# Compact recurrent state, attention work on GpSimd, rope summed in PSUM, search in two parts

## The diff under test

The state becomes compact, 64 columns for each head with no zero half; VectorE adds the sums once per step, and its decays move to GpSimd (`next_state`). GpSimd also takes the attention's norm factor, the rope's products, the token shift of the own tokens, the scaling of the probabilities, and the bonus operands; its level masks stay between them. The rope's two products are summed by TensorE in PSUM, and ScalarE copies them. The state's products contract over 64 rows and not 128, and are left out for g = 0. The gate's products leave the levels of g = 4 and stand beside the two matmuls of the group norm; one weight tile's load now waits for them, one other starts earlier. The search reads the scores in PSUM, and first finds each half's 8 best keys and the 8 best pairs of those, writes 8 index columns, and then the other 8; the gathers wait for 8 columns at a time.

```diff
-        PCM, SP_, BD = (words(1024 * i, 1024, P, buf=xT) for i in range(3))
+        state_now, state_sum = (words(2048 + 512 * i, 512, HD, buf=xT) for i in range(2))
...
-        held = words(9664, 1024, P)
+        held = words(9664, 512, HD)
+        kept_decay, held_decay = (words(32688 + 16 * i, 16, 2) for i in range(2))
...
+            load_tile(6)
...
-            sp.wait_ge(att_pe, AFTER_PE["gate"])
-            load_tile(KD + 3)
...
             sp.wait_ge(x_ready, 50)
             load_tile(KD + 4)
             sp.wait_ge(u_ready, 5)
             load_tile(KD + 5)
+            sp.wait_ge(att_pe, AFTER_PE["gate"])
+            load_tile(KD + 3)
...
+                    S_.activation(qa, qa, ACT.Copy, scale=gq8)
+                    S_.activation(ka, ka, ACT.Copy, scale=col("k_norm2"))
...
+                    S_.activation(r_y, r_s, ACT.Square).then_inc(qk_act, 1)
...
+                if (g, l) == (1, 0):
+                    act.wait_ge(att_pe, AFTER_PE["turned"])
+                    S_.activation(qa, ps[:, 6, 0:T].rearrange("p (c t) -> p c t", t=TO), ACT.Copy)
+                    S_.activation(ka, ps[:, 7, :].rearrange("p (c t) -> p c t", t=T), ACT.Copy).then_inc(qk_act, 1)
...
-                act.wait_ge(own_pe, OWN_PE[f"scores{h}"])
-                S_.activation(s1[:, 2 * h:2 * h + 2], ps[:, 6 + h, 0:T].rearrange("p (l n) -> p l n", n=P), ACT.Copy).then_inc(own_act, 1)
...
+            def rope_parts():
+                pool.wait_ge(qk_act, QK_ACT["root_squared"])
+                link(G_.tensor_tensor(r_y, r_y, r_m, ALU.mult))
+                link(G_.tensor_scalar(r_y, r_y, -0.5, 1.5, ALU.mult, ALU.add))
+                link(G_.tensor_tensor(r_y, r_y, r_s, ALU.mult))
+                G_.tensor_tensor(flat(qa), flat(qa), r_y[:, 0:256], ALU.mult)
+                link(G_.tensor_tensor(flat(ka), flat(ka), r_y[:, 256:768], ALU.mult))
+                pool.wait_ge(rope_in, 16)
+                G_.tensor_tensor(qcos, qa, cosQ.unsqueeze(1).to_broadcast([P, 8, TO]), ALU.mult)
+                G_.tensor_tensor(qsin, qa, sinQ.unsqueeze(1).to_broadcast([P, 8, TO]), ALU.mult)
+                G_.tensor_tensor(kcos, ka, cosT.unsqueeze(1).to_broadcast([P, 2, T]), ALU.mult)
+                G_.tensor_tensor(ksin, ka, sinT.unsqueeze(1).to_broadcast([P, 2, T]), ALU.mult).then_inc(att_pool, 1)
+            def probabilities():
+                pool.wait_ge(att_dve, AFTER_DVE["sums"])
+                G_.tensor_tensor(PRo.rearrange("p (n a) k -> p n a k", a=2), PRo.rearrange("p (n a) k -> p n a k", a=2),
+                                 g_den.unsqueeze(2).unsqueeze(3).to_broadcast([P, 4, 2, P]), ALU.mult).then_inc(att_pool, 1)
+            def next_state(g):
+                pool.wait_ge(dl_used, g)
+                if g == 1:
+                    G_.tensor_tensor(held, state_sum, spread_decay(held_decay[:, :, 0]), ALU.mult)
+                    G_.tensor_tensor(state_now, state_sum, spread_decay(kept_decay[:, :, 0]), ALU.mult).then_inc(bd_done, 1)
+                else:
+                    link(G_.tensor_tensor(state_now, state_sum, spread_decay(kept_decay[:, :, 1]), ALU.mult))
+                    link(G_.tensor_tensor(state_now, state_now, held, ALU.add))
+                    G_.tensor_tensor(held, state_sum, spread_decay(held_decay[:, :, 1]), ALU.mult).then_inc(bd_done, 1)
+            level_masks(0)
+            rope_parts()
+            level_masks(1)
+            own_receptance()
+            probabilities()
+            level_masks(2)
+            next_state(1)
+            own_keys_and_values()
+            level_masks(3)
+            next_state(2)
+            pool.wait_ge(att_dve, AFTER_DVE["bonus_scaled"])
+            G_.tensor_tensor(bonus_gate, bv, per_channel(PCOL["lnx_b"], 8), ALU.add).then_inc(att_pool, 1)
+            level_masks(4)
...
-                if e in (0, SLOTS):
-                    pool.wait_ge(slots_ready, 1 + e // SLOTS)
+                if e % 16 == 0:
+                    pool.wait_ge(slots_ready, 1 + e // 16)
...
-            def decay_spread(g):
-                if g == 0:
-                    v.wait_ge(own_turned, 2)
-                    V.memset(BD, 0.0).then_inc(bd0, 1)
-                    v.wait_ge(bd0, 1)
-                else:
-                    v.wait_ge(bd_done, g)
-                V.tensor_tensor(PCM, PC[:, :, ORDER[g]].unsqueeze(2).to_broadcast([P, 8, P]), blockones.unsqueeze(1).to_broadcast([P, 8, P]), ALU.mult).then_inc(pcm_done, 1)
-            def decayed_state(g):
-                v.wait_ge(pcm_done, g + 1)
-                V.tensor_tensor(SP_, BD, PCM, ALU.mult).then_inc(sp_done, 1)
...
-            def state_sum(g):
-                v.wait_ge(dl_used, 2 * g + 2)
+            def take_state_sums(g):
+                v.wait_ge(dl_ready, g + 1)
+                sums = ps[:, 2, :].rearrange("p (c t) -> p c t", t=HD)
                 if g == 0:
-                    V.tensor_tensor(BD, SP_, PCM, ALU.add).then_inc(bd_done, 1)
+                    V.tensor_tensor(state_now, sums, PC[:, :, ORDER[0]].unsqueeze(2).to_broadcast([P, 8, HD]), ALU.mult).then_inc(bd_done, 1)
                 else:
-                    link(V.tensor_tensor(PCM, SP_, PCM, ALU.add))
-            def state_kept(g):
-                if g == 1:
-                    V.tensor_scalar(held, PCM, unswapped, None, ALU.mult)
-                    V.tensor_scalar(BD, PCM, swapped, None, ALU.mult).then_inc(bd_done, 1)
-                    v.wait_ge(bd_done, 2)
-                if g == 2:
-                    link(V.scalar_tensor_tensor(BD, PCM, swapped, held, ALU.mult, ALU.add))
-                    V.tensor_scalar(held, PCM, unswapped, None, ALU.mult).then_inc(bd_done, 1)
+                    v.wait_ge(bd_done, g)
+                    V.tensor_tensor(state_sum, sums, state_now, ALU.add).then_inc(dl_used, 1)
...
-                    v.wait_ge(sp_done, g + 1)
-                    for j in range(2):
-                        v.wait_ge(dl_ready, 2 * g + j + 1)
-                        V.tensor_tensor(PCM[:, 4 * j:4 * j + 4], ps[:, 2 + j, :].rearrange("p (c t) -> p c t", t=P), PCM[:, 4 * j:4 * j + 4], ALU.mult).then_inc(dl_used, 1)
...
+            v.wait_ge(att_pe, AFTER_PE["gate"])
+            product = ps[:, 7, 0:T].rearrange("p (c t) -> p c t", t=TO)
+            V.tensor_tensor(gain_gate, product, per_channel("lnx_w", 8, TO), ALU.mult)
             link(V.tensor_tensor(flat(yr), flat(yr), r_y[:, 0:256], ALU.mult))
+            v.wait_ge(att_pool, AFTER_POOL["bonus_gate"])
+            V.tensor_tensor(bonus_gate, bonus_gate, product, ALU.mult).then_inc(att_dve, 1)
+            link(V.tensor_tensor(yr, yr, gain_gate, ALU.mult))
             v.wait_ge(att_dve, AFTER_DVE["gates"])
-            link(V.tensor_tensor(yr, yr, gain_gate, ALU.mult))
             V.tensor_tensor(yo[:, 0:8], yr, bonus_gate, ALU.add).then_inc(yo_rwkv, 1)
...
+            def first_keys(h):
                 halves_of = (2 * h, 2 * h + 1)
-                v.wait_ge(own_act, OWN_ACT[f"scores{h}"])
+                v.wait_ge(own_pe, OWN_PE[f"scores{h}"])
                 for l in halves_of:
-                    ins = V.max(topv[:, l, 0:8], s1[:, l])
+                    ins = V.max(topv[:, l, 0:8], score(l))
                 link(ins)
                 for l in halves_of:
-                    V.max_index(topi[:, l, 0:8], topv[:, l, 0:8], s1[:, l])
-                    ins = V.match_replace(s2[:, l], topv[:, l, 0:8], s1[:, l], LOWEST)
+                    V.max_index(topi[:, l, 0:8], topv[:, l, 0:8], score(l))
+                sums = cand2[:, h, 0:64]
+                link(V.tensor_tensor(sums.rearrange("p (a b) -> p a b", a=8), topv[:, 2 * h, 0:8].unsqueeze(2).to_broadcast([P, 8, 8]),
+                                     topv[:, 2 * h + 1, 0:8].unsqueeze(1).to_broadcast([P, 8, 8]), ALU.add))
+                V.tensor_copy(topif[:, 2 * h:2 * h + 2, 0:8], topi[:, 2 * h:2 * h + 2, 0:8])
+                link(V.max(best[:, h, 0:8], sums))
+                link(V.max_index(bi[:, h, 0:8], best[:, h, 0:8], sums))
...
+            def experts(h, part):
+                width = 8 * (part + 1)
+                at = slice(8 * part, 8 * part + 8)
+                V.tensor_single_scalar(ab[:, 0, h, at], bi[:, h, at], 3 + part, ALU.logical_shift_right)
+                link(V.tensor_single_scalar(ab[:, 1, h, at], bi[:, h, at], width - 1, ALU.bitwise_and))
+                link(V.tensor_copy(abf[:, :, h, at], ab[:, :, h, at]))
+                one_hot, picked = big1[:, :, 0:8, 0:width], big2[:, :, 0:8, 0:width]
+                shape = [P, 2, 8, width]
+                link(V.tensor_tensor(one_hot, abf[:, :, h, at].unsqueeze(3).to_broadcast(shape), iota[:, 0:width].unsqueeze(1).unsqueeze(1).to_broadcast(shape), ALU.is_equal))
+                link(V.tensor_tensor(picked, one_hot, topif[:, 2 * h:2 * h + 2, 0:width].unsqueeze(2).to_broadcast(shape), ALU.mult))
+                link(V.reduce_sum(keys12[:, :, at], picked, AX))
```

(124 more changed lines are left out.)

120 lines of the change are left out of this document (34 added, 86 removed).

## The program it belongs to

```python
def step(state, inp):                      # rwkv7_bidir, both directions
    r_t, w_t, k_t, v_t, kk_t, ka_t = inp
    sa = jnp.einsum('dbhij,dbhj->dbhi', state, -kk_t)
    state = (state * w_t[..., None, :] + sa[..., :, None] * ka_t[..., None, :]
             + v_t[..., :, None] * k_t[..., None, :])
    return state, jnp.einsum('dbhij,dbhj->dbhi', state, r_t)
...
y = ((y - mu) * lax.rsqrt(var + GN_EPS)).reshape(B, S, RWKV_W) * lnx_w + lnx_b
bonus = jnp.sum(r * k_mean * r_k, axis=-1, keepdims=True) * v
y_rwkv = (y + bonus.reshape(B, S, RWKV_W)) * g          # g = sigmoid(gl) @ g2
...
q = axial_rope(rmsnorm(q, q_norm_w), tabs) * HEAD_DIM ** -0.5      # axial_gqa
k = axial_rope(rmsnorm(k, k_norm_w), tabs)
p = jax.nn.softmax(jnp.einsum('bqkgd,bskd->bkgqs', q, k), axis=-1)
...
s = jnp.einsum('thpc,hpnc->thpn', (hf @ w_pq).reshape(T, 8, 2, 128), sub_keys)   # peer_ffn
s1, i1 = lax.top_k(s[:, :, 0], 16)
s2, i2 = lax.top_k(s[:, :, 1], 16)
cand = (s1[..., :, None] + s2[..., None, :]).reshape(T, 8, 256)
best, ci = lax.top_k(cand, 16)
expert = take(i1, ci // 16) * 128 + take(i2, ci % 16)
gate = softmax(best)
out = sum over the 128 chosen: gelu(h . u_tab[expert]) * gate * v_tab[expert]
```

## The kernel as it stood

| | us |
|---|---|
| time, median of 3 (lowest, highest) | 1643.21 (1641.18, 1644.49) |
| profiled execution, its own time | 1643.97 |
| its span, slowest core | 1642.2 |
| spans of the 8 cores | 1624.5 to 1642.2 |
| PE, DVE, ACT, POOL busy in the span | 1436.7, 940.5, 658.6, 155.0 |
| chain that ended last: PE, DMA, DVE, POOL | 77%, 10%, 8%, 1% |
| recurrence (g = 0 to 4) | about 1217 to 1388 of the span |
| group norm to first scores | about 1388 to 1425 |
| search of the first group of heads | 1425 to 1434 |
| gathers, from first issue | 1435 to the end |

### One profiled run, no edit

The page is one execution under the profiler, slowest core; times in us unless marked ns, Lnnn a source line. Parts: engine busy times, 40 slices in busy tenths (PEclk is TensorE's granted clock), DMA queues, the critical chain, the costliest instruction groups (busy, mean ns, idle before and its releaser), DMA issues.

```text
span 1642.2 us, 32621 instructions; the slowest of 8 cores (1624.5 to 1642.2 us)
## 1 busy us (share of the span) xinstructions
PE 1436.7 (87%) x14270; PEld 1194.0 (73%) x14270; DVE 940.5 (57%) x1374; ACT 658.6 (40%) x918; POOL 155.0 (9%) x157
## 2 busy tenths in 40 slices
PE   7999999999999999999999999999997878713223
PEld 6888888888888888888888888877686767300000
DVE  4556687666556556555545545667776643344443
ACT  4444654445555555544444444466432322200000
POOL 0000000220000000000000000000011111034332
PEclk9999999999999999999999999999998997855555
DMA  7976665777777777676679886866860265699997
GB/s 207 255 200 180 167 173 147 214 201 197 201 206 200 200 205 197 202 205 203 198 212 281 245 248 203 269 199 192 271 221 8 93 205 191 222 327 338 336 338 304
DMA packets 83375, 355.55 MB, mean 217 GB/s; under 512 B 9248, under 2 KB 9632, under 8 KB 70560
## 3 DMA queue, kind: packets, MB, share of 16 engines
q1 hardware_dynamic: 72720, 282.12, 58.3%
q0 software_dynamic: 9216, 67.11, 11.8%
q10 hardware_dynamic: 1296, 4.21, 0.9%
HBM read 353.15 MB, written 0.26 MB: 215 GB/s over the span
## 4 chain that ended last, share of the span: by engine, by line
PE 77%; DMA 10%; DVE 8%; issue 2%; ACT 2%; POOL 1%; SPq 0%; POOLq 0%; ACTq 0%; DVEq 0%
PE ps L1609 21%; PE ps L1611 21%; PE ps L1610 21%; DMA arena<-in_u_tab,arena 6%; DMA arena<-in_v_tab,arena 3%; PE ps L1932 2%; PE ps L1858 2%; DMA wring<-in_w_in 1%; DVE arena L1533 1%; DVE sring L873 1%; POOL arena L856 1%; PE ps L1607 1%; DVE arena L1413 1%; PE ps L2063 1%; PE ps L1717 1%
## 5 line engine op out<-in xcount | busy, mean ns | idle before, releaser
L873 DVE TENSOR_TENSOR sring<-wring,sring 128x1024 bf16<-128x1024 f32 x418 | 510.7, 1227 | 458.8 <-ACT sring L531 458.3
L531 ACT ACTIVATE sring<-wring 128x1024 bf16<-128x1024 f32 x418 | 438.0, 1052 | 389.3 <-PE ps L1611 359.8
L1609 PE MATMUL ps<-hbuf,sring 128*128 128x256 bf16 x2064 | 562.9, 273 | 4.0 <-DVE aux L1224 2.5
L1610 PE MATMUL ps<-hbuf,sring 128*128 128x256 bf16 x2064 | 562.6, 273 | 0.0
L1611 PE MATMUL ps<-hbuf,sring 128*128 128x256 bf16 x2064 | 562.6, 273 | 0.0
L1609 PE MATMUL ps<-arena,sring 128*128 128x256 bf16 x1280 | 348.9, 273 | 0.0
L1610 PE MATMUL ps<-arena,sring 128*128 128x256 bf16 x1280 | 348.9, 273 | 0.0
L1611 PE MATMUL ps<-arena,sring 128*128 128x256 bf16 x1280 | 348.9, 273 | 0.0
L1609 PEld LDWEIGHTS ps<-hbuf,sring 128*128 128x128 bf16 x2064 | 201.9, 98 | 44.9 <-issue 13.8
L1610 PEld LDWEIGHTS ps<-hbuf,sring 128*128 128x128 bf16 x2064 | 202.0, 98 | 23.4
L1611 PEld LDWEIGHTS ps<-hbuf,sring 128*128 128x128 bf16 x2064 | 201.9, 98 | 23.4
(11 more groups left out here) (409 smaller groups left out, 1162.1 us busy)
## 6 DMA issues: line engine op xcount, KB each, us to landing
wring<-in_w_in SPq DMA_DIRECT2D x136, 512.0 KB, 5.1
wring<-in_mlp_in SPq DMA_DIRECT2D x128, 512.0 KB, 4.6
wring<-in_mlp_out SPq DMA_DIRECT2D x128, 512.0 KB, 4.6
arena<-in_w_narrow SPq DMA_DIRECT2D x36, 512.0 KB, 7.3
wring<-in_w_out SPq DMA_DIRECT2D x32, 512.0 KB, 4.8
arena<-in_w_tail SPq DMA_DIRECT2D x11, 1024.0 KB, 7.5
wring<-in_w_tail SPq DMA_DIRECT2D x6, 1024.0 KB, 9.6
hbuf<-in_w_tail SPq DMA_DIRECT2D x6, 1024.0 KB, 10.2
```

The costliest lines, as they stand in the source:

```text
L531: S_.activation(sv[:, n % RING, 0], wv[:, n % RING], ACT.Copy).then_inc(hi_done, 1)
L873: V.tensor_tensor(sv[:, n % RING, 1], wv[:, n % RING], sv[:, n % RING, 0], ALU.subtract).then_inc(lo_done, 1)
L1609: mm(out, sv[:, b % RING, 0, k], hi(kt)[:, at], start=first, stop=False)
L1610: mm(out, sv[:, b % RING, 0, k], lo(kt)[:, at], start=False, stop=False)
```

## Expected

It took the gathers as bound by DMA bytes, the recurrence by TensorE with waits, and g = 4's levels by TensorE. Search 5, recurrence 6.5 and gate 1 made about 12 us less: 1631 us, range 1622 to 1641.

## Measured

The edit saved 1.1% of the run time.

The kernel after the change takes 1625.47 us by the median of its four executions, against 1642.99 us by the median of four before. The ratio is 0.9885 (95% interval 0.9868 to 0.9902). Run again for the experiments, on chip 0, the same kernel had a ratio of 0.9905 (0.9878 to 0.9932). The first four experiments ran on chip 7, the last one on chip 0.

What follows compares the result with a forecast made beforehand.

Steps and rivals of the forecast that it cites:

- The search: Between scores and gathers: 9.2 us search shrinks to 4 us; gathers start about 5 us earlier, the end moves along.
- The recurrence: Recurrence steps: VectorE loses about a third of its work in g = 0 to 2; 6 to 7 us less.
- 1.5 per step: Recurrence: of the 7.3 us in which TensorE is idle in g = 1, 1.5 us come back per step.
- 2 us for smaller products: Recurrence: about 2 us in all for fewer state products and the shorter hand-over.
- the idle term: Recurrence: the part of the gain from TensorE's idle time, taken as 1.5 us per step.
- The sum: Recurrence: 1.5 us per step of TensorE idle time plus about 2 us in all, giving 6 to 7 us.
- GpSimd has room: Recurrence: GpSimd, busy 6.3 of 35 us, can take the moved work at about twice VectorE's time for each.
- The gate: g = 4 and norm: 5 to 6 us come back, 4 to 5 are lost again; worth about 1 us.
- The gain: g = 4: four times 1.84 us of gate products leave its levels; 5 to 6 us come back.
- The loss: Norm at clock 0.50: two times 3.7 us of gate products don't fit waits of about 1.5 and 3; 4 to 5 us lost.
- the predicted 1 us: g = 4 and norm together: the gate's move is worth about 1 us net.
- The late tile loads: Ahead of the gathers: three tile loads start later, and the 11 idle us of DMA can hold them.

Runs made afterwards that it cites:

- The first four experiments: Kernel after with one part put back each: gate's products between levels 0.9867; search in one part 0.9914; attention on VectorE 0.9874; state as 128x128 blocks 0.9870.
- the last one: Kernel after run again unchanged, 1620.15 us (0.9905), and kernel after with state blocks and attention's work both back on VectorE, 1629.77 us (0.9959).

## Review

### Why the time came out in the range, and which steps were mis-sized

The main cause of the 17.5 us is in steps g = 0 to 3 of the recurrence, where TensorE waited for side jobs on VectorE. They fell from 138.8 to 125.6 us. With the state's blocks and the attention's work both put back on VectorE they took 138.7 us again, on a chip where the kernel after had 125.3, and the kernel took 9.6 us longer (1629.77 and 1620.15 us).

- The search: predicted that the gathers start about 5 us earlier and the end moves with them. Right: 5.4 us, from 10.1 to 4.7 us. With the search put back in one part the gathers kept their length (209.0 us) and the kernel had a median of 1627.1 us, where kernels with another part put back had 1621.6 to 1622.8 on the same chip.
- The recurrence: predicted 6 to 7 us, "1.5 per step" of TensorE's idle time and 2 us for smaller products. The mechanism was right and the size was half: 13.2 us. Most of what was missing is in the idle term. TensorE's idle time fell by 2.7, 3.3 and 2.4 us in g = 0, 1, 2 (from 7.1, 7.3 and 4.7), 8.4 us and not 4.5. The 1.5 was an estimate and came from no wait in the trace, while two of the waits in g = 0, of 1.99 and 3.34 us on the slowest core, stood behind jobs that the change moves off VectorE or drops.
- The other part is TensorE's own time. Its busy time in g = 0 fell by 4.3 us, from 28.0 to 23.7. The state's products took 5.8 us there before and 2.4 after; at a granted clock of 1.00 the same products took 4.2 us (in g = 2, before) and 2.3 (in g = 0 after, on two cores). So 1.9 us are fewer and smaller products, and about 1.6 the clock. The products of the levels, the same in both kernels, went from 13.0 to 11.8 us (11.6 at a clock of 1.00), the clock again. The sum charged idle time, but not the half clock that came with it, some 2.5 us in g = 0. The clock fell behind the first of the two waits on five of eight cores and inside the second on three. With only the state put back the mean clock of g = 0 was 0.87, with only the attention 0.94, as after, and with both 0.79: most of the loss goes with the state's blocks.
- What the sum also missed is that two loads met. By the traces the steps took 127.8 us with only the attention put back, 132.4 with only the state, 138.7 with both: 2.2 and 6.8 us alone and 13.1 together. The last is less sure than it looks: by the times both together were worth 9.6 us, close to the sum of the two.
- GpSimd has room: right. It was busy 24.4 us in these steps before and 50.3 after, out of 125.6, and took 1.81 us for a product of 768 columns that VectorE does in 0.96. No level mask came late: in g = 0 to 3 of all profiles no wait of TensorE, VectorE or ScalarE that GpSimd ended was longer than 0.18 us.
- The gate: predicted 5 to 6 us back from g = 4, 4 to 5 lost in the norm. Measured 3.7 and 2.6 us, net 1.1; in the other execution of the kernel after, on chip 0, the two stretches together took 33.2 us where the kernel before had 35.8 in its profile, net 2.6. With the products put back the two stretches took 35.8 us, as before. Both terms were oversized. The gain was read on the slowest core where its clock was 0.50: a quarter of the products, 8 records, was priced at 1.84 us; even on that core two of the four quarters took 1.08 us, and on core 1 all four did. The loss was read in the same way, and 16 records take 1.87 us in place of 3.46 on a core at a higher clock; and more of the products fitted into the norm's waits than was allowed for. The cores with the shortest norm went from 9.5 to 10.3 us and those with the longest from 12.0 to 13.9; that the median rose by 2.6 is because more cores had the lower clock. That the net came out near the predicted 1 us is luck: two errors of like size cancelled.
- The late tile loads: predicted to fit into DMA's 11 idle us. Wrong in the step, though no cost was found. The shorter search left a hole of 4.7 us, the last load landed behind the first gather's issue on six of eight cores, and the first gather landed 10.5 us behind its issue and not 6.8. With the search put back in one part the loads landed ahead of the first gather on five of six cores, and the gathers' stretch was 209.0 us, no shorter than in the other kernels on that chip (208.4 to 209.2).
- Not predicted: the gathers' stretch was 206.7 us before and 210.5 after. It is 208.0 to 209.2 us in all kernels built on the change, with the gate put back, with the search in one part, and with both loads back on VectorE. So neither the late tile loads nor the search's second half in front of the first products is shown to make it, and the kernel before was profiled only once, ahead of the experiments. This stays open; the kernel after had 210.5 in one execution and 208.4 in another, on chip 0, so some 2 us may be the chip's or the execution's.

That the time fell inside the range, 1622 to 1641 us, owes something to luck too: without the 3.8 us by which the gathers grew, it would have been near 1621.7.

A quarter of the gate's product before the change, timeline of TensorE on core 1:

```profile
1354.67 1.08 PE L1845 MATMUL ps<-arena 128*128 128x32 f32 x8
```

Half of the gate's product after the change, on core 0 and on core 2, timeline of TensorE:

```profile
1370.88 3.46 PE L2030 MATMUL ps<-arena 128*128 128x32 f32 x16
```

```profile
1368.95 1.87 PE L2030 MATMUL ps<-arena 128*128 128x32 f32 x16
```

### What to carry to other kernels

Where a chain of small products hops between engines, look for the place where side jobs stand ahead of the instruction that the next engine waits for. In this kernel, by the traces, moving one of two such jobs away gave 6.3 to 10.9 us, and the other one then 2.2 to 6.8. Size such a term from the waits in the trace and not by a flat amount per step: the flat 1.5 us here were 2.4 to 3.3. Before a row is used as a price, look at the granted clock of its window, and read it on several cores: 8 records of one product took 1.84 us at clock 0.50 and 1.08 at full clock. Work that ends in indices for gathers is best cut so that the first few indices leave early, when the gathers are bound by bytes: here 5.4 us, of which 4.3 to 5.5 us were seen in the time. Check then what else still uses DMA at that moment.

### What was not expected of the hardware

VectorE instructions with both inputs in SBUF took longer while GpSimd worked on SBUF. By form, VectorE in g = 0 to 3, lines of the kernel after, core 0 (busy, mean ns):

```profile
L1420 DVE TENSOR_TENSOR arena<-arena,ps 128x256 f32<-128x256 f32 x40 | 16.5, 419 | 7.4 <-PE ps L1947 6.6
...
L1377 DVE TENSOR_TENSOR arena<-arena,xT 128x512 f32<-128x512 f32 x9 | 7.0, 814 | 0.1
L1405 DVE TENSOR_TENSOR arena<-arena 128x512 f32<-128x512 f32 x5 | 6.4, 1286 | 0.0
```

The same three had means of 417, 686 and 889 ns before. The one with an input in PSUM is unchanged; the level mask (L1377) and the first subtraction of a step (L1405), both from SBUF, grew. (The 889 ns and the 1286 hold one subtraction more, that of g = 4, which took 1.70 us before and 1.42 after on this core. Those of g = 1 to 3 took 0.68 to 0.69 us before and 1.43 to 1.45 after.) The timelines of core 0 at the start of g = 1, VectorE and then GpSimd, show them beside each other:

```profile
1241.60 2.44 DVE L1377 TENSOR_TENSOR arena<-arena,xT 128x512 f32<-128x512 f32 x2
1243.96 0.68 DVE L1390 TENSOR_TENSOR xT<-ps,arena 128x512 f32<-128x512 f32 x1
1244.56 1.43 DVE L1405 TENSOR_TENSOR arena<-arena 128x512 f32<-128x512 f32 x1
```

```profile
1240.54 1.27 POOL L887 TENSOR_TENSOR aux<-arena 128x512 f32<-128x512 f32 x1
1241.77 1.72 POOL L888 TENSOR_TENSOR aux<-arena 128x512 f32<-128x512 f32 x1
1244.18 4.17 POOL L866 TENSOR_TENSOR arena<-arena,xT 128x512 f32<-128x512 f32 x3 [0.69 <-DVE arena L1377]
```

Two masks took 2.44 us and not 1.4 while GpSimd made the rope's products, and the subtraction took 1.43 us and not 0.69 while GpSimd made its own level masks; the sum between them, with an input in PSUM, took 0.68. The Trainium skill, "SBUF — State Buffer", section "SBUF: two separate sides", says that VectorE and GpSimd share one pair of ports as an exclusive lock, taken for a whole instruction, and that a VectorE instruction with two SBUF inputs needs it against a GpSimd instruction that reads SBUF. The rows agree, and so does the row with an input in PSUM. For the subtraction the experiments tell which part of the change did it. With the attention back on VectorE it still took 1.45 to 1.48 us in g = 1 to 3 on this core; with the state put back in blocks it took 0.68 to 0.69 again on all six cores. So it is the new sum of the states, which stands ahead of the subtraction and lets GpSimd's masks begin first. Some 0.8 us (the subtraction alone) to 1.8 us (the three rows above) per step came back as longer VectorE instructions; how much of that reached the chain no run shows.
